# PEER experts of a two-layer decoder: rows gathered token by token, or both tables streamed against a dense gate matrix

## The chip, the core and the metric

The kernel runs on one core of one Trainium2 chip. The metric is the device time of one execution in microseconds, as the median of several runs. The core has TensorE (PE in the profile; PEld are its weight loads), VectorE (DVE), ScalarE (ACT), GpSimd (POOL) and SyncE (SP, which here only issues DMAs), each with its own instruction stream, run in order; semaphores tie the streams together. All numbers are FP32.

## What is computed

Two layers, each a mixer and a PEER channel mixer, over 256 tokens of 1024 features, with a norm behind each part. The mixers (RWKV-7 beside mLSTM in layer 0, forgetting attention in layer 1) are the same in both kernels. The PEER part picks, for every token and each of 8 heads, 16 of 16384 single-neuron experts:

```python
def block(xb):                               # 128 tokens
    T = xb.shape[0]
    q = (xb @ w_q).reshape(T, PEER_HEADS, 2, PEER_DHALF)
    s1 = jnp.einsum('thd,hnd->thn', q[:, :, 0], sub_k1)
    s2 = jnp.einsum('thd,hnd->thn', q[:, :, 1], sub_k2)
    v1, i1 = lax.top_k(s1, K)
    v2, i2 = lax.top_k(s2, K)
    cand = (v1[..., :, None] + v2[..., None, :]).reshape(T, PEER_HEADS, K * K)
    sc, ci = lax.top_k(cand, K)
    e1 = jnp.take_along_axis(i1, ci // K, axis=-1)
    e2 = jnp.take_along_axis(i2, ci % K, axis=-1)
    eid = e1 * PEER_NKEYS + e2               # 128 experts per token
    gate = jax.nn.softmax(sc.astype(jnp.float32), axis=-1).astype(xb.dtype)
    act = jax.nn.gelu(jnp.einsum('td,thkd->thk', xb, u_tab[eid]), approximate=False)
    return jnp.einsum('thk,thkd->td', gate * act, v_tab[eid])
```

`u_tab` and `v_tab` are 16384 x 1024 each, 67 MB, one pair a layer.

## The kernel before

The tokens stand in two blocks of 128 (b = 0, 1), one token to a partition. Every engine's program is written out by hand, and the order of the code is the order of the work; `bank_plan` hands the eight PSUM banks out in that order. Matrices arrive as strips of 256 columns (1 MB) in a ring of three buffers (`wring`), which SP refills as each is used up. A projection is 16 matmuls of 128x128 weights on a strip (L620, `project`); over 256 tokens they are 128x256, over one block 128x128.

The host lays every expert's row of `u` and `v` side by side, 8 KB. For a block, GpSimd gathers for one of the 128 slots at a time the row that each token chose, 1 MB into one of ten ring places (L587). VectorE multiplies the `u` half with the token and sums (L1870, `Stream.dot`), which gives the hidden value of that slot. ScalarE applies Gelu for two slots at once (L1327), multiplies with the gate (L1332) and spreads the weight over a diagonal (L1340, `ident` times a column). TensorE multiplies the diagonal with the `v` half, two matmuls of 128x512, which add up in two banks (L996, `Experts.row`). There are 4 x 128 = 512 such slots in the kernel.

The hand-written order mixes this into all other work: `ex.pairs(...)` on each engine takes the next few slots between the pieces of the following stage. So the experts of layer 0, block 1 run beside layer 1's mixer of block 0, and so on; layer 1 is done block by block and reads its weights twice.

`route` on VectorE (L1796 to L1856) picks the experts of a pair of heads: the best 16 of each half's scores by two rounds of eight, the best 16 of the 256 sums, then indices by comparison with a ramp. ScalarE gives the Exp of the gates (L1366). `Stream.combine` (L1908) adds the sums to the residual, `layer_norm` (L1507, L1510) follows. In layer 1, L1043 and L1046 are the attention logits, L1962 their mask and maximum, L1420 the Exp.

Of the kernel before, what the change touches and what calls it, by code (L numbers as in the profile page):

```python
# [27 lines left out]
U32 = mybir.dt.uint32  # L28
# [46 lines left out]

def later_pairs(g, hook):

    return 1

def tail_pairs(hook):

    return int(hook in (0, 1, 2, 4, 5, 6))

def routed_pairs(g, hook):

    return int((8 * g + hook) % 3 != 2)

def pairs_before_exp(g):

    return sum(routed_pairs(j, i) for j in range(g + 1) for i in range(8 if j < g else 6))

NEW_PAIRS, EARLY_PAIRS = 2, 2
RMS_PAIRS = 2
OUT_PAIRS, NORM_PAIRS = 1, 3
QUERY_PAIRS = 1  # L100

def strip_pairs(i):

    return 1

def attention_pairs(s):

    return 2 if s < STEPS else 0  # L110

def on_vector(n, s):

    return False

def row_orders():

    pe, dve = {}, {}  # L120
    for n in range(2 * NB):
        for s in range(SLOTS):
            rows = dve if on_vector(n, s) else pe
            rows[(n, s)] = len(rows)
    return pe, dve

PE_ROW, DVE_ROW = row_orders()

def rows_before(rows, n):

    return sum(1 for m, _ in rows if m < n)

def gates_before(n, h):

    groups = FIRST_GROUPS if n == 0 else PAIRS
    earlier = len(FIRST_GROUPS) + (n - 1) * GROUPS if n else 0
    return earlier + next(i for i, (h0, h1) in enumerate(groups) if h0 <= h < h1) + 1  # L140

# [26 lines left out]

def attention_plan(b):

    order = []
    for s in range(STEPS + 2):
        if s < STEPS:
            order += [("att", FH * b + 2 * s), ("att", FH * b + 2 * s + 1)]
        if 1 <= s < STEPS + 1:
            order.append(("att_turn", STEPS * b + s - 1))
        if s >= 2 and (s - 2) % 4 == 3:
            order.append(("att_out", 2 * b + (s - 2) // 4))
    return order

NORMS = [(0, 0), (0, 1), (1, 0), (2, 0), (1, 1), (2, 1), (3, 0), (3, 1)]

NORM_LOADS = [sum(NORMS[i][0] != NORMS[i - 1][0] for i in range(1, e + 1)) + 1 for e in range(len(NORMS))]

def bank_plan():
# [12 lines left out]
    plan += [("x_turn", 2), ("peer_q", 2), ("peer_s", 1), ("experts", 2)]  # L200
    for h in range(2, EH):
        plan += [("peer_q", 1)] * (h < EH - 1) + [("peer_s", 1)]
    for b in range(NB):
        plan += [("experts", 2), ("x_turn", 2), ("fox_f", 1), ("fox_qk", 4), ("fox_v", 2), ("fox_og", 2), ("fox_rms", 4)]
        plan += [(name, 1) for name, _ in attention_plan(b)]
        plan += [("o_turn", 2), ("mix_out", 2), ("x_turn", 2)] + [("peer_q", 1), ("peer_s", 1)] * GROUPS
    plan += [("experts", 2)]
# [3 lines left out]
def build(nc, T, out):  # L211
    ROWS, NROWS = parameter_rows()
    ctx = ExitStack()
    with ctx:
# [13 lines left out]
        for name, n in bank_plan():  # L228
            for _ in range(n):
                k = seen.get(name, 0)  # L230
                seen[name] = k + 1
                ticket[(name, k)] = len(order)

                fills[(name, k)] = max(fills.values(), default=0) + (name != "experts")
                order.append((name, k))
# [4 lines left out]
        turn, shared = 0, 8  # L240
        for name, k in order:
            if name == "experts":
                shared, at = 4, 4 + k % 4
            elif name == "att_out":
                at = 3
            elif name in ("att", "att_turn"):
                at = turn % 3
                turn += 1
            else:
                at = turn % shared  # L250
# [22 lines left out]
        iota16 = sb("iota16", [P, TOPK])  # L273
# [16 lines left out]
        acc = masks[:]  # L290
# [20 lines left out]

        def add_strips(w, c0, c1, name, first, per):
# [17 lines left out]
        for b in range(NB):  # L330
            strips.append((T["l1_w_in_rest"].rearrange("p (k n) -> p k n", k=KT), P, "fox_f", b))
            add_strips("l1_w_in", 0, 2 * D, "fox_qk", 4 * b, 0.5)
            add_strips("l1_w_in", 2 * D, 3 * D, "fox_v", 2 * b, 0.5)
            add_strips("l1_w_in", 3 * D, 4 * D, "fox_og", 2 * b, 0.5)
            add_strips("l1_w_out", 0, D, "mix_out", 4 + 2 * b, 0.5)
            add_strips("l1_peer_wq", 0, 2048, "peer_q", EH + 1 + 4 * b, 0.5)
# [52 lines left out]

        ring = [cut(2 * D * place, 2 * D) for place in RING_PLACES]  # L390
        behind = lambda at, n: cut(RING * 2 * D + at, n)
        sc1 = behind(0, 2048).rearrange("p (i n) -> p i n", i=16)
        keyT = behind(4096, 2048).rearrange("p (i n) -> p i n", i=16)
        qT = behind(6144, 4096).rearrange("p (i n) -> p i n", i=16)
        sc = [behind(at, 2048).rearrange("p (i n) -> p i n", i=16) for at in (10240, 2048)]
        cand = behind(12288, 512).rearrange("p (h n) -> p h n", h=2)
        scr = behind(12800, 512)
        onehot = behind(13312, 512).rearrange("p (h k j) -> p h k j", h=2, k=TOPK)
        v16 = behind(13824, 64).rearrange("p (i k) -> p i k", i=4)
        i16f = behind(13888, 64).rearrange("p (h two k) -> p h two k", h=2, two=2)  # L400
        csc = behind(13952, 32).rearrange("p (h k) -> p h k", h=2)
        hilo = behind(13984, 64).rearrange("p (w h k) -> p w h k", w=2, h=2)
        e12 = behind(14048, 64).rearrange("p (w h k) -> p w h k", w=2, h=2)
        eidf = behind(14112, 32)
        gate = behind(14144, NB * SLOTS).rearrange("p (b s) -> p b s", b=NB)
        hid = behind(14400, NB * SLOTS).rearrange("p (b s) -> p b s", b=NB)
        ga = behind(14656, NB * SLOTS).rearrange("p (b s) -> p b s", b=NB)
        gsum = behind(14912, 2 * EH)
        uints = behind(14928, 416).bitcast(U32)
# [3 lines left out]
        eid = uints[:, 160:416].rearrange("p (b s) -> p b s", b=NB)  # L413
        diag = [behind(15360 + j * P, P) if j < 4 else early[:, (j - 4) * P:(j - 3) * P] for j in range(DIAGS)]
        qT1 = behind(6144, 2048).rearrange("p (i n) -> p i n", i=16)

        ogs = behind(6144, D)
        qc = behind(7168, 1024).rearrange("p (t n) -> p t n", t=8)  # L420
        kc = behind(8192, 2048).rearrange("p (t n) -> p t n", t=8)
        fv = behind(2048, 2048).rearrange("p (b n) -> p b n", b=NB)
        SQ = behind(10240, 2048).rearrange("p (t n) -> p t n", t=16)
        lg = behind(10240, 2 * 512).rearrange("p (j q n) -> p j q n", j=2, q=2)
# [1636 lines left out]
```

## Time and profile before

| | |
|---|---|
| runs | 1757.52, 1757.79, 1759.15 us; median 1757.79 |
| span of the profiled execution | 1748.6 us |
| TensorE busy | 1519.2 us, 87% |
| VectorE, ScalarE, GpSimd busy | 61%, 35%, 33% |
| moved by DMA | 638.46 MB, 365 GB/s in the mean |
| chain that ended last | TensorE 55%, DMA 30%, VectorE 7%, ScalarE 5% |

The span is counted from the first to the last instruction of the execution that was profiled; the runs are timed from outside. A matmul's row shows when it passed through the array from its first column to its last, and a stream of them overlaps, so the distance from start to start is the price in a stream, not the mean of one. In this trace a matmul of FP32 stands as two rows and a transpose as one: counts behind an "x" in TensorE's rows are rows, while the pieces of the program's order below count instructions. The program's start shows it, first of TensorE's order before; L645 and L620 are 16 matmuls to a strip of the first projections, and L670 and L677 prepare the recurrence:

```order
L645 MATMUL psum<-xT,wring 128x256 x8
L620 MATMUL psum<-xT,wring 128x256 x104
L670 MATMUL psum<-arena 128x256 x12
L677 MATMUL psum<-arena,pair_ones 128x512 x2
L620 MATMUL psum<-xT,wring 128x256 x64
```

After, the same instructions stand there in the same number (as L624, L599, L649 and L656):

```order
L624 MATMUL psum<-xT,wring 128x256 x8
L599 MATMUL psum<-xT,wring 128x256 x104
L649 MATMUL psum<-arena 128x256 x12
L656 MATMUL psum<-arena,pair_ones 128x512 x2
L599 MATMUL psum<-xT,wring 128x256 x64
```

Nothing moved here; where the order has 104, the chain of waits has 208 rows of L620.

### The profile page before, as it was taken

The page shows a single profiled execution, that of the slowest core. Times are in us where ns is not written, and L with a number is a line of the kernel's source. Part 1 is how long each engine was busy: PE and PEld are TensorE (multiplying, and loading weights), DVE is VectorE, ACT ScalarE, POOL GpSimd, SP SyncE. Part 2 cuts the span into 40 slices and gives each one's busy share as a digit, 9 for nine tenths or more (in the row PEclk, how much of TensorE's full clock was granted, in tenths as well). Part 3 has the DMA queues.
Part 4 walks back from the last instruction along what each step waited for, and adds up shares of the span by engine and source line. Part 5 has one row for each costly group of instructions (what it writes and reads, how often), then busy time and mean ns, then how long its engine had stood idle before and what let it go on. Part 6 is the DMA issues. An engine that isn't in the chain of part 4 may idle for free.

```text
span 1748.6 us, 18660 instructions
## 1 busy us (share of the span) xinstructions
PE 1519.2 (87%) x6028; PEld 906.1 (52%) x6028; DVE 1062.6 (61%) x2507; ACT 605.5 (35%) x1767; POOL 581.8 (33%) x561
## 2 busy tenths in 40 slices
PE   8999998998777779989899879988999978777775
PEld 7789887663222336654457437654557423222222
DVE  1695545677888873335546467655556468864554
ACT  1435312333333332246522332356632333332222
POOL 2000002245444532324332433324442535444331
PEclk9999989999999999999999999999999999999999
DMA  7320216999999999999999999999999999999996
GB/s 254 100 97 26 75 72 262 374 389 427 427 426 427 426 427 422 426 427 427 426 422 425 424 427 424 426 426 427 427 367 424 395 427 427 427 427 427 427 427 266
DMA packets 92929, 638.46 MB, mean 365 GB/s; under 512 B 11168, under 2 KB 13216, under 8 KB 16544
## 3 DMA queue, kind: packets, MB, share of 16 engines
q0 software_dynamic: 73728, 536.90, 73.2%
q1 hardware_dynamic: 19104, 100.35, 14.6%
q8 instruction: 50, 0.82, 0.2%
q14 instruction: 47, 0.39, 0.1%
HBM read 636.17 MB, written 1.05 MB: 364 GB/s over the span
## 4 chain that ended last, share of the span: by engine, by line
PE 55%; DMA 30%; DVE 7%; ACT 5%; issue 2%; POOL 1%; SPq 0%; ACTq 0%; POOLq 0%; DVEq 0%
DMA arena<-l_peer_uv,arena 29%; PE psum L996 25%; PE psum L620 15%; PE psum L977 4%; DVE arena L1870 3%; POOL arena L587 1%; PE psum L731 1%; PE psum L721 1%; PE psum L841 1%; PE psum L730 1%; PE psum L904 1%; PE psum L630 1%; ACT L1327 1%; PE psum L922 1%; ACT early L1340 1%
## 5 line engine op out<-in xcount | busy, mean ns | idle before, releaser
L587 POOL DMA_INDIRECT arena<-l_peer_uv,arena x512 | 568.6, 1111 | 1057.9 <-PE psum L996 828.9
L1870 DVE CUSTOM_DVE_ANT_0 arena<-arena,xres 128x1024 f32<-128x1024 f32 x512 | 619.4, 1223 | 409.9 <-DMA arena<-l_peer_uv,arena 405.3
L996 PE MATMUL psum<-arena 128*128 128x512 f32 x1024 | 477.8, 611 | 93.8 <-ACT arena L1340 93.7
L996 PE MATMUL psum<-arena,early 128*128 128x512 f32 x1024 | 474.4, 608 | 96.5 <-ACT early L1340 87.7
L996 PEld LDWEIGHTS psum<-arena,early 128*128 128x128 f32 x1024 | 188.8, 192 | 355.4 <-issue 209.0
L996 PEld LDWEIGHTS psum<-arena 128*128 128x128 f32 x1024 | 190.3, 194 | 352.2 <-issue 208.3
L620 PE MATMUL psum<-xT,wring 128*128 128x128 f32 (+2 forms) x1664 | 257.8, 314 | 3.1 <-ACT xT L1121 3.0
L620 PEld LDWEIGHTS psum<-xT,wring 128*128 128x128 f32 (+1 forms) x1664 | 236.1, 190 | 35.7 <-issue 12.8
L1327 ACT ACTIVATE arena<-arena 128x2 f32<-128x2 f32 x256 | 52.0, 203 | 579.3 <-DVE arena L1870 579.0
L1121 ACT COPY arena<-psum 64x256 f32<-64x256 f32 (+3 forms) x144 | 62.0, 453 | 226.1 <-PE psum L620 138.1
L1332 ACT ACTIVATE arena<-arena 128x1 f32<-128x1 f32 x512 | 123.4, 287 | 24.1 <-ACT arena L1327 0.4
L1340 ACT ACTIVATE early<-ident,arena 128x128 f32<-128x128 f32 x256 | 86.9, 387 | 0.0
L1340 ACT ACTIVATE arena<-ident,arena 128x128 f32<-128x128 f32 x256 | 86.9, 387 | 0.0
L977 PE MATMUL psum<-wring,xT 128*128 128x256 f32 x256 | 58.0, 380 | 0.0
L977 PEld LDWEIGHTS psum<-wring,xT 128*128 128x128 f32 x256 | 48.4, 190 | 13.9 <-issue 5.7
L1327 ACT ACT_TABLE_LOAD x41 | 52.6, 1283 | 0.7
L1796 DVE MAX8 arena<-arena 128x8 f32<-128x128 f32 (+1 forms) x96 | 26.1, 326 | 33.0 <-ACT arena L1121 32.4
L1870 DVE DVE_READ_ACCUMULATOR2_ANT arena<- 128x1 f32 x512 | 42.2, 82 | 0.0
L1385 ACT ACTIVATE arena<-psum 128x512 f32<-128x512 f32 x8 | 4.8, 597 | 82.4 <-PE psum L620 82.4
L1962 DVE CUSTOM_DVE_ANT_0 arena<-psum,causal_ts 128x128 f32<-128x128 f32 (+1 forms) x32 | 10.2, 355 | 37.8 <-PE psum L1046 33.4
L1800 DVE FIND_INDEX8 arena<-arena 128x8 uint32<-128x128 f32 (+1 forms) x96 | 31.6, 330 | 0.0
L1801 DVE MATCH_REPLACE8 arena<-arena 128x128 f32<-128x128 f32 (+1 forms) x96 | 30.8, 321 | 0.0
(241 smaller groups left out, 1176.4 us busy)
## 6 DMA issues: line engine op xcount, KB each, us to landing
wring<-l_w_in SPq DMA_DIRECT2D x46, 1024.0 KB
wring<-l_peer_wq SPq DMA_DIRECT2D x22, 1024.0 KB
wring<-l_w_out SPq DMA_DIRECT2D x11, 1024.0 KB
arena<-l_peer_uv,arena POOLq DMA_INDIRECT x512
ln_par<-l_ln_g SPq DMA_DIRECT2D x6, 512.0 KB
ln_par<-l_ln_b SPq DMA_DIRECT2D x6, 512.0 KB
arena<-l_peer_keys SPq DMA_DIRECT2D x2, 1024.0 KB, 8.0
arena<-l_peer_wq SPq DMA_DIRECT2D x2, 1024.0 KB, 4.9
```

Source lines behind the costliest of these rows:

```text
L587: pool.indirect_dma_start(out=ring[g % RING], out_offset=None, in_=T[f"l{l}_peer_uv"], in_offset=bass.IndirectOffsetOnAxis(ap=eid[:, b, s: ...
L620: last = mm(ps, w[:, k, c0:c0 + cols], xT[:, k, tok], start=(k == 0), stop=(k == KT - 1))
L977: last = mm(ps[:, i * STRIP:(i + 1) * STRIP], lhs(kt), w[:, kt, :], start=(kt == 0), stop=(kt == KT - 1))
L996: last = mm(self.ps[c], diag[k % DIAGS], ring[g % RING][:, D + c * 512:D + (c + 1) * 512], start=not self.begun, stop=True, skip_group_che ...
L1121: return nc.scalar.copy(out_, in_)
L1327: af(ga[:, self.b, 2 * p:2 * p + 2], hid[:, self.b, 2 * p:2 * p + 2], ACT.Gelu).then_inc(S("gelued"), 1)
L1332: af(w, w, ACT.Copy, scale=gate[:, self.b, s:s + 1]).then_inc(S("weights"), 1)
L1340: af(diag[k % DIAGS], ident[:], ACT.Copy, scale=ga[:, self.b, s:s + 1]).then_inc(S("diags_made"), 1)
L1796: st.then(v.max(vals[:, i, 0:8], src[:, i, :]))
L1800: st.then(v.max_index(idx[:, i, 0:8], vals[:, i, 0:8], src[:, i, :]))
L1801: st.then(v.match_replace(scratch[:, i, :], vals[:, i, 0:8], src[:, i, :], -BIG))
L1870: v.tensor_tensor_reduce(out=u, in0=u, in1=xres[:, self.b, :], scale=1.0, scalar=0.0, op0=ALU.mult, op1=ALU.add, accum_out=hid[:, self.b, ...
```

## The change

The host now lays `u` out in 64 strips of 256 experts, transposed so that features stand on partitions, and `v` in 64 strips of 256 experts with experts on partitions. Both are read whole, once a layer, through `wring`. GpSimd gathers nothing. An expert's number is 128 times its tile (`e1`) plus its partition (`e2`).

- Hidden values: for each strip 16 matmuls of 128x256 give two tiles of 128 experts for all 256 tokens; ScalarE's Gelu puts them into `H` (partition, block, tile, token), which takes 32768 of the arena's columns.
- Gates: the routing leaves tile, partition and gate of each token's 128 choices in `chosen`; three transposes (`turn_choices`) put choices on partitions, tokens on columns. For four tokens, a quad, VectorE makes four one-hots over tiles, times the gate (`gated_hots`), and ScalarE four over partitions (`plain_hots`): the distance |ramp - e2|, then the positive part of one minus it. One matmul of 128x128 a token multiplies the two, which sums the gates into a dense matrix: 64 quads a layer (32 of each block).
- Product: for the tiles that are already in `H`, VectorE multiplies from PSUM (`spread`). For those still to come, ScalarE copies the gates into `H` (`spread_raw`), the Gelu goes to a small buffer (`fresh`) and VectorE multiplies there (`mix_strip`). Both read the bank token by token with a step of 128 elements and write runs of four.
- Sum: 512 matmuls of 128x512, `H` against the strips of `v`, with both blocks' sums open in four banks; the last three strips are held so that block 0 ends first.
- Layer 1's mixer runs over both blocks at once, with the weights of the projections read once, and beside nothing else.

`ITEMS` sets the order: 15 strips, the transposes of block 0, strips 15 to 46 with one quad of block 0 behind each, strip 47, the transposes of block 1, then strips 48 to 62 with two or three quads behind each, strip 63, the sum. The routing of block 1 stands on VectorE among the quads of block 0.

```diff
+TILES = NK
+TABLE_STRIPS = TILES // 2
+QUADS = P // 4
+HELD = 3
+def expert_items():
+    quads_after = {15 + q: [(0, q)] for q in range(QUADS)}
+    left = [(1, q) for q in range(QUADS)]
+    for j in range(48, 63):
+        n = 3 if j in (54, 60) else 2
+        quads_after[j], left = left[:n], left[n:]
...
+    for j in range(TABLE_STRIPS):
+        items.append(("hid", j, 0))
+        if j in (14, 47):
+            items.append(("g_turn", 0 if j == 14 else 1, 0))
+        items += [("gmat", b, q) for b, q in quads_after.get(j, [])]
...
-            pool.indirect_dma_start(out=ring[g % RING], out_offset=None, in_=T[f"l{l}_peer_uv"],
...
+            def spread(l, b, q):                       # TensorE
+                n = (NB * l + b) * QUADS + q
+                ps = claim(pe, "gmat", n).rearrange("p (t n) -> p t n", t=4)
+                pe.wait_ge(S("gated_hots"), n + 1)
+                pe.wait_ge(S("plain_hots"), n + 1)
+                for t in range(4):
+                    last = mm(ps[:, t, :], plain[n % 2][:, t, :], gated[n % 2][:, t, :], start=True, stop=True)
+                done(last, "gmat")
+            def hidden(l, j):
+                w = next_strip(pe)
+                ps = claim(pe, "hid", TABLE_STRIPS * l + j).rearrange("p (i n) -> p i n", i=2)
+                for i in range(2):
+                    last = project(ps[:, i, :], w, P * i, P)
+                done(last, "hid")
+            def weighted_sum(l):
+                sums = [[claim(pe, "experts", 4 * l + 2 * b + c) for c in range(2)] for b in range(NB)]
+                pe.wait_ge(S("gmat_taken"), NB * QUADS * (l + 1))
...
+                    for i in range(2):
+                        for c in range(2):
+                            last = mm(sums[b][c], H[:, b, 2 * j + i, :], flat[:, i * D + c * 512:i * D + (c + 1) * 512],
...
-                    for c in range(2):
-                        last = mm(self.ps[c], diag[k % DIAGS], ring[g % RING][:, D + c * 512:D + (c + 1) * 512],
...
+            def plain_hots(n):                         # ScalarE
+                b, q = n // QUADS % NB, n % QUADS
+                x = plain[n % 2]
+                for t in range(4):
+                    c = 4 * q + t
+                    st.then(af(x[:, t, :], iota[:], ACT.Abs, bias=turned[:, b, 1, c:c + 1], scale=1.0))
+                st.settle()
+                af(x, x, ACT.Relu, bias=ONE, scale=-1.0).then_inc(S("plain_hots"), 1)
+            def spread_raw(l, b, q):
+                n = (NB * l + b) * QUADS + q
+                ps = full(act, "gmat", n).rearrange("p (t n) -> p n t", t=4)
+                i = 2 * AHEAD[(b, q)]
+                copy(H[:, b, i:TILES, 4 * q:4 * q + 4], ps[:, i:TILES, :]).then_inc(S("gmat_raw"), 1)
+                if q < QUADS - 2:
+                    plain_hots(n + 2)
...
+            def gated_hots(n):                         # VectorE
+                b, q = n // QUADS % NB, n % QUADS
+                for t in range(4):
+                    c = 4 * q + t
+                    last = ts(gated[n % 2][:, t, :], iota[:], turned[:, b, 0, c:c + 1], turned[:, b, 2, c:c + 1],
+                              ALU.is_equal, ALU.mult)
+                last.then_inc(S("gated_hots"), 1)
+            def spread(l, b, q):
...
+                x = H[:, b, 0:i, 4 * q:4 * q + 4]
+                dve.wait_ge(S("gmat_raw"), n + 1)
+                taken(tt(x, ps[:, 0:i, :], x, ALU.mult), "gmat")
+                if q < QUADS - 2:
+                    gated_hots(n + 2)
+            def mix_strip(l, j):
...
+                        x = H[:, b, 2 * j:2 * j + 2, 0:n[b]]
+                        last = tt(x, x, fresh[j % 2][:, b, :, 0:n[b]], ALU.mult)
...
-                v.tensor_tensor_reduce(out=u, in0=u, in1=xres[:, self.b, :], scale=1.0, scalar=0.0, op0=ALU.mult,
...
+            experts(0)
+            mixer1()
+            experts(1)
```

What stands on TensorE after the norm of layer 0's mixer, first before, in layer 1's projections, where rows of experts (L996) stand between the strips (L620, L977):

```order
L620 MATMUL psum<-xT,wring 128x128 x16
L996 MATMUL psum<-arena,early 128x512 x4
L620 MATMUL psum<-xT,wring 128x128 x16
L996 MATMUL psum<-arena,early 128x512 x4
L977 MATMUL psum<-wring,xT 128x256 x8
L996 MATMUL psum<-arena,early 128x512 x4
```

And after, around strip 47 of a layer (L599 is now the strip of a table, L970 a quad's product with its one-hots in `masks` or `mrows`, L960 the transposes of the choices):

```order
L599 MATMUL psum<-xT,wring 128x256 x16
L970 MATMUL psum<-mrows 128x128 x4
L599 MATMUL psum<-xT,wring 128x256 x16
L960 MATMUL psum<-ident,arena 128x128 x3
L599 MATMUL psum<-xT,wring 128x256 x16
L970 MATMUL psum<-masks 128x128 x4
L970 MATMUL psum<-mrows 128x128 x4
L599 MATMUL psum<-xT,wring 128x256 x16
```

Rows of experts and projections no longer alternate; strips alternate with quads, one to a strip in block 0 and two or three in block 1.

On ScalarE, before, one pair of slots (Gelu, two weights, two diagonals):

```order
L1327 ACTIVATE arena<-arena 128x2
L1332 ACTIVATE arena<-arena 128x1 x2
L1340 ACTIVATE arena<-ident,arena 128x128 x2
L1327 ACTIVATE arena<-arena 128x2
L1332 ACTIVATE arena<-arena 128x1 x2
```

And after, the quads behind one strip of block 1 (L1373 and L1375 are the Gelu's pieces, L1174 the copy of gates into `H`, L1396 the distance, L1398 the positive part):

```order
L1373 ACTIVATE mrows<-psum 128x256
L1373 ACTIVATE mrows<-psum 128x2x8
L1375 ACTIVATE arena<-psum 128x2x120
L1174 COPY arena<-psum 128x28x4
L1396 ACTIVATE masks<-iota,arena 128x128 x4
L1398 ACTIVATE masks<-masks,cexp 128x512
L1174 COPY arena<-psum 128x28x4
L1396 ACTIVATE mrows<-iota,arena 128x128 x4
L1398 ACTIVATE mrows<-mrows,cexp 128x512
```

The one-hots of a quad stand behind the copy of the quad two before it, and no load of a table stands in the piece.

## Rows read from the trace of the kernel before

**Rows 1.** Page, part 1: busy us (share of the span) xinstructions.

```profile
PE 1519.2 (87%) x6028; PEld 906.1 (52%) x6028; DVE 1062.6 (61%) x2507; ACT 605.5 (35%) x1767; POOL 581.8 (33%) x561
```

**Rows 2.** Busy time by stretch: stretch, its us, each engine (instructions), PEclk, DMA share, GB/s.

```profile
12.00:57.00 45.00, 45.00 (x210) 39.60 (x210) 6.50 (x15) 8.50 (x14) 0.31 (x2) 1.00 0.63 224
...
430.00:600.00 170.00, 126.05 (x273) 48.87 (x272) 143.78 (x419) 54.32 (x182) 76.35 (x70) 1.00 1.01 427
```

**Rows 3.** Page, part 3, the queue of the gathers: packets, MB, share of 16 engines.

```profile
q0 software_dynamic: 73728, 536.90, 73.2%
```

**Rows 4.** Chain that ended last, in order of time: start us, us, what.

```profile
12.65 44.91 PE psum L620 x208
...
408.05 16.08 DMA arena<-l_peer_uv,arena
...
515.19 18.02 DMA arena<-l_peer_uv,arena
```

**Rows 5.** DMA issues: KB each, median us from issue to landing.

```profile
arena<-l_peer_keys SPq DMA_DIRECT2D x2, 1024.0 KB, 8.0
arena<-l_peer_wq SPq DMA_DIRECT2D x2, 1024.0 KB, 4.9
...
xres<-x SPq DMA_DIRECT2D x1, 1024.0 KB, 12.0
```

**Rows 6.** TensorE in order of time, 395 to 410 and 1320 to 1345: start us, us.

```profile
397.32 7.03 PE L996 MATMUL psum<-arena,early 128*128 128x512 f32 x16
404.18 3.60 PE L996 MATMUL psum<-arena 128*128 128x512 f32 x8
...
1323.07 3.74 PE L620 MATMUL psum<-xT,wring 128*128 128x128 f32 x32
1326.64 3.60 PE L996 MATMUL psum<-arena 128*128 128x512 f32 x8
```

**Rows 7.** TensorE in order of time, where the first queries of layer 0 begin.

```profile
288.55 8.84 PE L620 MATMUL psum<-xT,arena 128*128 128x128 f32 x64 [0.73 <-ACT xT L1121]
297.23 7.07 PE L620 MATMUL psum<-xT,wring 128*128 128x256 f32 x32
```

**Rows 8.** ScalarE's groups by line and shape: busy us, mean ns of one | idle before.

```profile
L1340 ACT ACTIVATE early<-ident,arena 128x128 f32<-128x128 f32 x256 | 86.9, 387 | 0.0
...
L1121 ACT COPY arena<-psum 128x512 f32<-128x512 f32 x52 | 29.8, 588 | 200.1 <-PE psum L620 134.2 <-PE psum L977 37.3 <-PE psum L922 12.7
L1366 ACT ACT_TABLE_LOAD x17 | 21.8, 1283 | 0.3
...
L1121 ACT COPY arena<-psum 128x256 f32<-128x256 f32 x48 | 16.8, 369 | 11.3 <-PE psum L922 6.2 <-PE psum L620 3.9 <-PE psum L630 0.9
...
L1408 ACT ACTIVATE arena<-psum,cexp 128x512 f32<-128x512 f32 x8 | 4.8, 681 | 0.0
```

**Rows 9.** VectorE's groups by line and shape, columns as in rows 8.

```profile
L1695 DVE TENSOR_TENSOR arena<-arena,psum 128x512 f32<-128x512 f32 x16 | 10.8, 672 | 0.0
...
L1847 DVE TENSOR_TENSOR arena<-arena 128x256 f32<-128x256 f32 x4 | 1.7, 424 | 0.1
...
L1591 DVE TENSOR_SCALAR arena<-arena,pars 128x256 f32<-128x256 f32 x4 | 1.1, 349 | 0.0
```

**Rows 10.** VectorE's routing lines with their shapes together, the largest and the smallest group.

```profile
L1800 DVE FIND_INDEX8 arena<-arena 128x8 uint32<-128x128 f32 (+1 forms) x96 | 31.6, 330 | 0.0
...
L1855 DVE RECIPROCAL arena<-arena 128x2 f32<-128x2 f32 (+1 forms) x17 | 2.8, 166 | 0.6
```

**Rows 11.** All engines in order of time, one step of attention in block 0.

```profile
790.86 0.49 PE L1043 MATMUL psum<-arena 64*128 64x128 f32 x4
...
792.63 0.19 ACT L1420 ACTIVATION_READ_ACCUMULATOR arena<-arena,mrows 128x1 f32 x1
```

**Rows 12.** VectorE in order of time, behind the last matmul.

```profile
1738.96 1.28 DVE L1908 SCALAR_TENSOR_TENSOR xres<-xres,psum 128x512 f32<-128x512 f32 x2 [4.89 <-PE psum L996]
...
1743.36 1.28 DVE L1510 SCALAR_TENSOR_TENSOR xres<-xres,lnrs,ln_par 128x1024 f32<-128x1024 f32 x1
```

More of the change, by code:

```diff
@@ L128 @@
[L128 to L133 removed]
+TILES = NK
[8 more added lines that the diff above has]
+        quads_after[j], left = left[:n], left[n:]
+    assert not left
+    items = []
+    for j in range(TABLE_STRIPS):
[3 more added lines that the diff above has]
+        items += [("gmat", b, q) for b, q in quads_after.get(j, [])]
+    return items
@@ new lines, with strips_ahead, spread_tokens @@
+ITEMS = expert_items()
+def strips_ahead():
+    ahead, n = {}, 0
+    for kind, b, q in ITEMS:
+        if kind == "hid":
+            n += 1
+        elif kind == "gmat":
+            ahead[(b, q)] = n
+    return ahead
+AHEAD = strips_ahead()
+assert 0 < min(AHEAD.values()) and max(AHEAD.values()) < TABLE_STRIPS
+def spread_tokens(j, b):
+    return 4 * sum(AHEAD[(b, q)] <= j for q in range(QUADS))
+FIRST_MIXED = min(j for j in range(TABLE_STRIPS) if spread_tokens(j, 0) or spread_tokens(j, 1))
@@ L310, in build, with add_tables @@
         strips = []
+        def add_tables(l):
+            for j in range(TABLE_STRIPS):
+                strips.append((T[f"l{l}_peer_u"][j].rearrange("p (k n) -> p k n", k=KT), STRIP, "hid", TABLE_STRIPS * l + j))
+            for j in range(TABLE_STRIPS):
+                last = j == TABLE_STRIPS - 1
+                strips.append((T[f"l{l}_peer_v"][j].rearrange("p (k n) -> p k n", k=KT), STRIP, "experts" if last else "table",
+                               4 * l + 3 if last else (TABLE_STRIPS - 1) * l + j))
         def add_strips(w, c0, c1, name, first, per):
@@ L1037, in mixer1, with attention @@
+            def attention(b, beside):
                 w = P * (b + 1)
@@ new lines, in experts, with exps @@
+            def experts(l):
+                first = [(h0, h1) for h0, h1 in (FIRST_GROUPS[1:] if l == 0 else PAIRS)]
+                second = list(PAIRS)
+                def exps(groups, b, n):
+                    for _ in range(n):
+                        gate_exp(NB * l + b, *groups.pop(0))
+                exps(first, 0, exps_after_strip(l, -1))
+                for kind, j, q in ITEMS:
+                    if kind == "hid":
+                        hidden(l, j)
+                        exps(first, 0, exps_after_strip(l, j))
+                    elif kind == "g_turn":
+                        take_choices(l, j)
+                    else:
+                        spread_raw(l, j, q)
+                        if (j, q) in [(0, n) for n in QUADS_BEFORE_EXP]:
+                            exps(second, 1, 1)
+                assert not first and not second
@@ new lines, in route, with combine @@
+                        go(v.tensor_reduce(chosen[:, b, w, slots], onehot[:, hs].rearrange("p h k j -> p (h k) j"),
+                                           AX_X, ALU.add))
+                    if g:
+                        normalise(*groups[g - 1])
+                normalise(*groups[-1])
+            def combine(l, b):
+                for c, x in enumerate(halves(b)):
+                    k = 4 * l + 2 * b + c
+                    taken(stt(x, x, ALPHA, full(dve, "experts", k), ALU.mult, ALU.add), "experts")
+                    dve.wait_ge(S("experts_taken"), k + 1)
+                    half_stats(b, c)
+                layer_norm(2 + 4 * l + b, 2)
```

912 lines of the change are left out of this document (421 added, 491 removed).

## The prediction

> **What bounds the kernel now.** I read the share of busy time first, then the busy time by stretch, then the chain. TensorE is busy for 87% of the span [rows 1], but that is no bound throughout: from 430 to 600 it works 126 us of 170, while the DMA engines are full at 427 GB/s [rows 2]. The queue of gathers alone carries 536.9 MB [rows 3]; at 427 GB/s that is 1257 us, and layer 1's weights share the engines. The chain agrees: between rows of L996 it lies on a gather for 16 to 18 us at a time [rows 4]. What matters for the change is that under this long transfer TensorE does the mixer of layer 1, the queries and the products of L996 all at once. The profiled execution spans 1748.6 us, the median of the runs is 1757.8; I carry the 9.2 us between them over.
>
> **What the change removes.** 512 gathers, 512 dot products, 512 diagonals and 1024 matmuls at L996. Each layer streams both tables instead: 128 strips of 1 MB, 268 MB in all for two layers, 629 us at 427 GB/s. So DMA stops being the bound. But the products are now with all 16384 experts, where before they were with a token's 128, and they stand on TensorE: 64 strips of 16 matmuls, 64 quads of 4 and 512 products a layer. And nothing of them lies beside the mixer of layer 1 any more: the stages follow one another on TensorE, and I sum them there.
>
> **Prices on TensorE.** They come from starts, and from counts of matmuls in the program's order, since each stands as two rows. 104 matmuls of 128x256 fill 44.91 us as 208 rows [rows 4]: 432 ns each, 6.91 us for a strip of 16. Sixteen rows, that is eight matmuls, of 128x512 begin at 397.32 and the next at 404.18 [rows 6]: 858 ns. Sixteen matmuls of 128x128 (32 rows) from 1323.07 to 1326.64 [rows 6]: 223 ns. All this stood at a granted clock of 1.00, the 2.4 GHz level [rows 2].
>
> **Ahead of the experts: 346 us.** Mixer 0 stays. In the trace the first query strip of both blocks starts at 297.23, 32 rows in 7.07 us [rows 7]. From there six strips (41.5) and 28 score matmuls (6.2) follow, without rows of L996 between, and 1 us of waits: 346.
>
> **One layer of experts: 943 us.**
> (a) Strips 0 to 14: 15 x 6.91 = 103.7. ScalarE's Gelu of 128x512 hides (588 ns for a copy of that shape [rows 8]). VectorE routes block 0 meanwhile: the routing lines sum to 270.8 us for 16 pairs of heads, of which [rows 10] are the largest and the smallest of 20 groups; 16.9 a pair, so four pairs end some 50 us before the transposes at 450. Transposes of the choices and the first one-hots cost 0.7 for each block: 1.4.
> (b) 32 strips with one quad of block 0 each: TensorE 6.91 + 4 x 0.223 = 7.80, or 249.6. ScalarE per quad: four Abs of 128x128 by L1340 (387 ns for the first; 86.9 us for 256 in pairs leave 290 for a second [rows 8]) 1.26, 0.1 until the last is through, and a Relu of 128x512 by L1408 (681 [rows 8]): 2.0. The copy of its part of the quad, 260 elements, 0.40 (369 and 588 ns for 256 and 512 [rows 8]); the Gelu in three pieces 0.85; Exps of the other block's routing with their table loads (1283 ns [rows 8]) 0.35 on average: 3.6 of 7.80, hidden. VectorE per quad: four one-hots 0.95 (by L1591's 349 ns for 256 columns [rows 9], less for 128), product 0.42 and mixing 0.29 (by L1847's 424 for 256 [rows 9]): 1.66; 32 of them and four pairs of routing are 121 of 249.6, hidden. Without TensorE's cover, ScalarE's 3.6 would be the pace.
> (c) Strip 47 is 6.9. Then 15 strips, 32 quads of block 1, and the last strip: 15 x 6.91 + 32 x 0.89 + 6.91 = 139.1. ScalarE needs 1 + 4 + 15 x 0.85 + 32 x 0.21 + 30 x 2.0 = 84.5, VectorE about 62, both hidden in the mean. But a third quad behind one strip (there are two such) waits for its one-hot, which is started only behind the copy of the first: 2 x 1.6 = 3.2. So the distance-and-positive-part form costs next to nothing here. The order has no table load between Gelu, Abs and Relu.
> (d) The sum: 512 x 0.858 = 439.3.
> 103.7 + 1.4 + 249.6 + 6.9 + 139.1 + 3.2 + 439.3 = 943, twice 1886. Ends per layer: 935 with all waits gone, 975 if ScalarE and VectorE cost a wait of 1 us at half of the strips.
>
> **Mixer of layer 1, now bare: 290 us.** Before it lay under the gathers. Combine, norm, transposes and 40 half-width matmuls: 10.9 a block, 21.8 (block 0's sum ends early, so the second norm hides). Fourteen strips: 96.8. Sigmoid, Ln and Exp with table loads behind the last: 14. Attention: a step runs from its first matmul at 790.86 to the second Exp's sum at 792.63 [rows 11], 2.0 us, two in flight; I take 1.6 a step in block 0 and 3.0 with twice the keys, ten each, four output strips of half width (13.8), and 6 of turns and gate products: 66. Output of block 1 (13.8), turns (6.8) and eight query groups of 32 x 0.223 with a copy and scores behind (8.8 each, 70.4): 91. 21.8 + 96.8 + 14 + 66 + 91 = 290; ends 265 and 315, since the overlap of ScalarE's gaps is not in the trace. **The end: 9.7**, as from 1738.96, through the norm that begins at 1743.36 [rows 12], to the span's 1748.6, with block 0's combine ahead of it.
>
> 346 + 1886 + 290 + 9.7 = 2532, and 9.2: **2541 us**, 45% slower. With all gaps gone (layers 935, mixer 265) it would be 2500.
>
> **A rule on the price.** By [rows 4] 208 rows take 44.91 us, 216 ns a row; that a matmul is two of them is read from the order. 
>
> **Rivals.**
> 1. Faster than before: a row is a matmul, and a strip costs 3.46 us. Then a layer's strips take 51.9, the quads of block 0 go at 4.2 each (ScalarE's 3.6 and VectorE's routing nearly bind: 134), ScalarE sets (c) at 88, the sum is 220: 499 with the 5 of strip 47 and transposes. Ahead 322, mixer 188, end 10.5: 322 + 998 + 188 + 10.5 + 9.2, some 1526 to 1528. For it: rows by themselves read so. Against it: the order has 112 matmuls of 128x256 in the first stream, not 208 of L620 alone, and a pair of slots at L996 is four matmuls in the order and eight rows of 3.6 us in the trace [rows 6]. The point from which it decides: of my sum some 2170 us go by TensorE's price, and the loss of 783 is undone when that price falls to 0.64 of mine, 4.4 us a strip.
> 2. The clock is not held. Before, the granted clock is 1.00 where TensorE is busy throughout from 12 to 57 [rows 2], the longest such stretch that I read; after, it is busy without a gap for 400 us at a time. If the grant fell to 0.9 in the mean, 1886 and 250 of the mixer would grow by 11%: about 2775. Against: no loss appears in the densest stretch.
> 3. Reading the gates with a step of 128 elements and writing runs of four is slow on VectorE and ScalarE. No row shows that form; contiguous 128x512 from PSUM takes 672 ns [rows 9]. Up to six times that price stays under 7.80 a strip in (b); at eight times the product alone is 3.4, VectorE with routing leads, and (b) and (c) grow by 29 a layer or more: 2600 to 2720.
> 4. A strip comes late. A buffer is refilled when its strip is used up, so a strip takes the larger of 6.91 and (6.91 + L)/3, where L is the time from issue to landing: L would have to pass 13.8, where loads of 1 MB landed in 4.9, 8.0 and 12.0 [rows 5]. At L = 16, 0.73 more for each of 256: 2728.
>
> **How the numbers follow.** My own case with the ends of its terms spans 2495 (layers 935, mixer 265) to 2640 (layers 975, mixer 315, rounded up): 0.83. Rival 2: 0.08. Rivals 3 and 4 beyond the range: 0.05. Below 2495 but slower: 0.02. Rival 1: 0.02. The range holds 8 in 10 and a little more without the rivals: 2495 to 2640. Faster by over 0.2% (about what a measurement of this kernel can tell from no change) 0.02, within it 0.00, slower 0.98.
>
> **What would show it.** Right: TensorE busy for over 95% of each layer's experts, strips of 6.91 us in (a), pairs of rows of L997 every 0.858; ScalarE and VectorE idle for over half of (b); DMA near 150 GB/s in the strips (1 MB in 6.91 us); mixer of layer 1 between 265 and 315 with idle TensorE in attention. Wrong: strips of 3.5 us, a granted clock below 1.00 in the sum, waits of TensorE on the strips or on the one-hots beyond 3 us a layer, a quad's product above 1 us.

## The result, and the profile after

The changed kernel takes 2550.24 us in the median (2549.74 to 2551.47), the kernel before 1757.65: 1.4513 times as long, with a 95% interval of 1.448 to 1.4546. The forecast was 2541, with a range of 2495 to 2640.

The page of the changed kernel, first its busy times, then its DMA queue (the gathers of [rows 3] are gone), then the DMA issue of one of the two tables:

```profile
PE 2482.9 (97%) x10968; PEld 1818.2 (71%) x10968; DVE 689.6 (27%) x2228; ACT 583.6 (23%) x1507; POOL 13.3 (1%) x49
...
q1 hardware_dynamic: 52048, 349.40, 39.7%
...
wring<-l_peer_u SPq DMA_DIRECT2D x128, 1024.0 KB, 4.9
```

In [rows 1] TensorE was busy for 87% and every other engine between 33 and 61%; now TensorE holds 97% and no other engine that computes exceeds 27%. The DMA engines are at two fifths, where [rows 2] had them full. VectorE went from 1062.6 to 689.6 us of work and GpSimd from 581.8 to 13.3: all of that was saved, and none of it was what the time now depends on.

Busy time by stretch. Columns: stretch, its us, then PE, PEld, DVE, ACT, POOL (instructions), granted clock, DMA share, GB/s. The rows are, in order: all ahead of the experts; layer 0's strips 0 to 14 with the turn, (a); its strips with quads of block 0, (b); strip 47; block 1's quads and the last strip, (c); the sum, (d); layer 1's mixer in four pieces (norms with the first strips, other strips and pair sums, attention, output and queries); the sum of layer 1; the end.

```profile
0.00:346.10 346.10, 328.52 (x2140) 291.97 (x2141) 182.98 (x423) 102.91 (x210) 13.32 (x49) 0.96 0.30 103
346.10:450.00 103.90, 103.90 (x485) 91.45 (x485) 35.07 (x156) 20.23 (x29) 0.00 (x0) 1.00 0.44 151
450.00:699.60 249.60, 249.60 (x1283) 223.17 (x1281) 107.93 (x417) 107.50 (x301) 0.00 (x0) 1.00 0.39 135
699.60:706.90 7.30, 7.30 (x38) 6.42 (x37) 0.97 (x2) 0.50 (x3) 0.00 (x0) 1.00 0.41 145
706.90:853.40 146.50, 141.37 (x770) 127.53 (x769) 61.38 (x190) 77.46 (x241) 0.00 (x0) 0.99 0.34 116
853.40:1293.10 439.70, 439.70 (x1027) 194.72 (x1027) 6.36 (x10) 2.24 (x4) 0.00 (x0) 1.00 0.45 153
1293.10:1355.90 62.80, 61.35 (x368) 55.94 (x367) 6.03 (x9) 11.20 (x23) 0.00 (x0) 1.00 0.45 156
1355.90:1425.90 70.00, 62.34 (x275) 51.53 (x274) 6.02 (x10) 22.80 (x34) 0.00 (x0) 0.98 0.47 165
1425.90:1490.00 64.10, 57.72 (x344) 48.65 (x345) 29.66 (x99) 18.28 (x68) 0.00 (x0) 0.79 0.18 66
1490.00:1593.40 103.40, 90.80 (x667) 85.44 (x667) 35.67 (x129) 12.31 (x22) 0.00 (x0) 0.93 0.50 185
...
2099.20:2538.80 439.60, 439.60 (x1025) 194.36 (x1023) 6.37 (x10) 2.24 (x4) 0.00 (x0) 1.00 0.44 152
2538.80:2547.90 9.10, 0.02 (x1) 0.00 (x0) 5.60 (x8) 0.29 (x1) 0.00 (x0) 0.69 0.14 58
```

In (a), (b) and (d) TensorE is busy without any gap at a granted clock of 1.00, the 2.4 GHz level, while in (b) VectorE and ScalarE each work 108 of 250 us. These three stages are 1586 of the 2548 us in both layers together. The DMA engines bring 151 GB/s in (a): 1 MB in 6.9 us.

TensorE in order of time (start us, us, rows; idle before and its releaser in brackets), around the first quads of block 1 and at the start of the sum in layer 0, and last the first quad of block 1 in layer 1:

```profile
716.26 2.05 PE L970 MATMUL psum<-masks 128*128 128x128 f32 x8 [2.28 <-issue]
718.10 1.77 PE L970 MATMUL psum<-mrows 128*128 128x128 f32 x8
719.71 7.07 PE L599 MATMUL psum<-xT,wring 128*128 128x256 f32 x32
726.62 1.05 PE L970 MATMUL psum<-masks 128*128 128x128 f32 x8
...
773.47 1.13 PE L970 MATMUL psum<-masks 128*128 128x128 f32 x8 [1.44 <-ACT masks L1398]
...
828.17 1.13 PE L970 MATMUL psum<-mrows 128*128 128x128 f32 x8 [1.41 <-DVE mrows L1919]
...
853.43 439.63 PE L997 MATMUL psum<-wring,arena 128*128 128x512 f32 x1024
...
1963.48 1.13 PE L970 MATMUL psum<-masks 128*128 128x128 f32 x8 [2.28 <-issue]
```

A strip is 32 rows from 719.71 to 726.62, 6.91 us; the sum's 1024 rows are 512 matmuls of the program in 439.6. Only three places of a layer's experts make TensorE wait: the turn of block 1, and the third quad behind a strip, twice. Behind the wait of 2.28 the two quads take 2.05 and 1.77 where the others take 1.05: the granted clock had fallen (its row stands with the clock below). In layer 1 the same wait of 2.28 stands at the same place, and the two quads behind it take 1.13 each, so the length of a wait alone does not decide.

### The profile page after: what moved, and what is told of

The parts are those of the page before. It is cut to its first block, busy times and chain, and to the rows that moved or that the text cites. A ratio compares the mean times of both kernels' runs of the same rounds, so it can differ in the third digit from the quotient of the medians.

```text
span 2547.9 us, 27073 instructions
## 1 busy us (share of the span) xinstructions
PE 2482.9 (97%) x10968; PEld 1818.2 (71%) x10968; DVE 689.6 (27%) x2228; ACT 583.6 (23%) x1507; POOL 13.3 (1%) x49
## 3 DMA queue, kind: packets, MB, share of 16 engines
q8 instruction: 88, 1.44, 0.2%
HBM read 348.33 MB, written 1.05 MB: 137 GB/s over the span
## 4 chain that ended last, share of the span: by engine, by line
PE 96%; DVE 2%; ACT 1%; DMA 1%; issue 0%; SPq 0%; DVEq 0%
PE psum L599 45%; PE psum L997 34%; PE psum L970 4%; PE psum L1062 2%; PE psum L710 1%; PE psum L700 1%; PE psum L901 1%; PE psum L820 1%; PE psum L1097 1%; PE psum L709 1%; PE psum L883 1%; PE psum L609 1%; PE psum L1154 0%; PE psum L1131 0%; PE psum L952 0%
## 5 line engine op out<-in xcount | busy, mean ns | idle before, releaser
L599 PE MATMUL psum<-xT,wring 128*128 128x256 f32 (+1 forms) x5568 | 1157.5, 368 | 4.1 <-ACT xT L1174 2.8
L599 PEld LDWEIGHTS psum<-xT,wring 128*128 128x128 f32 x5568 | 1000.6, 191 | 128.2 <-ACT xT L1174 4.1
L997 PE MATMUL psum<-wring,arena 128*128 128x512 f32 x2048 | 879.3, 592 | 0.0
L997 PEld LDWEIGHTS psum<-wring,arena 128*128 128x128 f32 x2048 | 389.1, 190 | 489.0 <-issue 488.9
L1174 ACT COPY arena<-psum 128x512 f32<-128x512 f32 (+20 forms) x253 | 89.1, 363 | 197.0 <-PE psum L599 127.2
L1396 ACT ACTIVATE masks<-iota,arena 128x128 f32<-128x128 f32 x256 | 81.8, 393 | 0.0
L1396 ACT ACTIVATE mrows<-iota,arena 128x128 f32<-128x128 f32 x256 | 81.7, 392 | 0.0
L1919 DVE TENSOR_SCALAR masks<-iota,arena 128x128 f32<-128x128 f32 x256 | 70.9, 340 | 30.3 <-ACT arena L1174 30.3
L970 PE MATMUL psum<-masks 128*128 128x128 f32 x512 | 68.7, 278 | 7.4 <-issue 4.6
L970 PEld LDWEIGHTS psum<-masks 128*128 128x128 f32 x512 | 66.8, 194 | 11.0 <-issue 8.5
L970 PE MATMUL psum<-mrows 128*128 128x128 f32 x512 | 68.5, 277 | 2.8 <-DVE mrows L1919 2.8
L1919 DVE TENSOR_SCALAR mrows<-iota,arena 128x128 f32<-128x128 f32 x256 | 70.8, 340 | 0.0
L970 PEld LDWEIGHTS psum<-mrows 128*128 128x128 f32 x512 | 66.5, 194 | 5.5 <-issue 3.1
L1373 ACT ACTIVATE early<-psum 128x256 f32<-128x256 f32 (+20 forms) x62 | 17.4, 305 | 206.5 <-PE psum L599 206.5
L1373 ACT ACTIVATE mrows<-psum 128x256 f32<-128x256 f32 (+8 forms) x64 | 18.0, 307 | 195.7 <-PE psum L599 195.7
```

Of the source, the lines that this page charges most:

```text
L599: last = mm(ps, w[:, k, c0:c0 + cols], xT[:, k, tok], start=(k == 0), stop=(k == KT - 1))
L970: last = mm(ps[:, t, :], plain[n % 2][:, t, :], gated[n % 2][:, t, :], start=True, stop=True)
L997: last = mm(sums[b][c], H[:, b, 2 * j + i, :], flat[:, i * D + c * 512:i * D + (c + 1) * 512], start=(j == 0 and i == 0), stop=(j == TABLE ...
L1174: return nc.scalar.copy(out_, in_)
L1373: last = af(fresh[j % 2][:, b, :, 0:n], ps[:, b, :, 0:n], ACT.Gelu)
L1396: st.then(af(x[:, t, :], iota[:], ACT.Abs, bias=turned[:, b, 1, c:c + 1], scale=1.0))
```

## The experiments

Unless it says otherwise, each kernel is the changed one with the one edit shown. The time of a run with several timings is a median, and ratios are against the kernel before.

### Half of the matmuls

```diff
-                    last = project(ps[:, i, :], w, P * i, P)
+                    for k in range(KT // 2):
+                        last = mm(ps[:, i, :], w[:, k, P * i:P * i + P], xT[:, k, :], start=(k == 0), stop=(k == KT // 2 - 1))
...
-                            last = mm(sums[b][c], H[:, b, 2 * j + i, :], flat[:, i * D + c * 512:i * D + (c + 1) * 512],
+                            last = mm(sums[b][c][:, 0:256], H[:, b, 2 * j + i, :], flat[:, i * D + c * 512:i * D + c * 512 + 256],
```

> Every expert strip does half of its TensorE work: the hidden values sum over 512 of the 1024 features, the sums make 256 of every 512 columns; the rest is left out, all 128 strips a layer are still loaded, and gates and one-hots stay whole. If TensorE's price per FP32 matmul made the loss, a strip falls from 6.91 to 3.46 us: (a) 104 to 52, (b) to 32 x 4.35 = 139, (c) to ScalarE's 84.5 and a strip, 88, the sum from 439.6 to 220, a layer from 947 to 507 with the turns, and the time to about 1670 us. If the loss is in the loads or in the reads with a step, the strips stay near 6.9 us and the time stays above 2400.

1689.6 us, a ratio of 0.9618 (0.9582 to 0.9654), 20 above the 1670 expected. Busy time by stretch, columns as above, for (a), (b), (c) and the sum of layer 0:

```profile
350.70:402.80 52.10, 52.10 (x245) 45.85 (x244) 35.08 (x156) 20.18 (x29) 0.00 (x0) 1.00 0.83 295
402.80:544.00 141.20, 141.20 (x781) 127.75 (x780) 108.06 (x419) 106.62 (x302) 0.00 (x0) 1.00 0.70 244
...
548.80:638.00 89.20, 82.99 (x499) 76.10 (x498) 60.95 (x189) 74.34 (x231) 0.00 (x0) 0.98 0.51 182
638.00:863.00 225.00, 222.09 (x1026) 194.20 (x1024) 5.72 (x10) 2.24 (x4) 0.00 (x0) 1.00 0.84 297
```

52 for 104, 141 for 250, 225 for 440: the time goes with the number of matmuls and their width, and the layer takes 512 us for 947. The loads, of the same size as before, now come at 295 GB/s and still keep up; only in the sum does TensorE wait for strips, by 2.8 of the 5 us that it takes above half. So neither the stream of tables nor the reads with a step made the loss. It also shows what would be next: at half the price of a matmul, three quarters of the cover in (b) are used up (VectorE and ScalarE 108 and 107 of 141), and in (c) TensorE waits for the one-hots.

### Only the upper halves of the words

```diff
+BF16 = mybir.dt.bfloat16
+def hi(x):
+    return x.bitcast(BF16)[:, 1::2]
...
+                        last = mm(ps[:, i, :], hi(w[:, k, P * i:P * i + P]), hi(xT[:, k, :]), start=(k == 0), stop=(k == KT - 1))
...
+                            last = mm(sums[b][c], hi(H[:, b, 2 * j + i, :]),
+                                      hi(flat[:, i * D + c * 512:i * D + (c + 1) * 512]),
```

> The expert matmuls read only the upper 16 bits of each FP32 word (as bf16, with a step of two), of tables, activations and hidden values; the lower halves are left out, everything else is FP32 as before. No row so far has the price of such a matmul: it lies between nothing and FP32's. If it is a quarter of FP32's, or less, the strips are bound by the loads: 1 MB at the 427 GB/s of the kernel before are 2.46 us, so (a) 37, (b) 32 x 3.6 to 4.2 by ScalarE and VectorE = 115 to 134, (c) 88, the sum 157, a layer 400 to 425, the time 1460 to 1510 and below the kernel before. At half of FP32's price, about 1670. If loads through three buffers land late (12 us from issue to landing) a strip takes 4.6 and the time is about 1750 or more.

1536.09 us (1520.96 to 1542.47), 0.8726 of the kernel before (0.8665 to 0.8787). It is faster than both kernels, at a lower precision of the expert products, and 26 us above the 1510 that ended the expectation for a small price. TensorE's first strips of layer 0 and the end of its sum, in order of time:

```profile
351.25 5.60 PE L982 MATMUL psum<-xT,wring 128*128 128x256 bf16 x48
358.18 1.99 PE L982 MATMUL psum<-xT,wring 128*128 128x256 bf16 x16 [1.33 <-DMA wring<-l_peer_u]
...
774.88 1.89 PE L1001 MATMUL psum<-wring,arena 128*128 128x512 bf16 x4 [5.68 <-DMA wring<-l_peer_v]
777.00 3.65 PE L1001 MATMUL psum<-wring,arena 128*128 128x512 bf16 x11 [0.23 <-issue]
```

And busy time by stretch, roughly (a), (b) with strip 47, (c), and most of the sum:

```profile
351.20:395.00 43.80, 32.19 (x255) 24.32 (x255) 35.65 (x159) 21.88 (x35) 0.00 (x0) 0.96 0.92 353
395.00:512.00 117.00, 94.62 (x796) 80.28 (x793) 106.21 (x424) 105.91 (x313) 0.00 (x0) 0.99 0.86 317
512.00:592.40 80.40, 66.86 (x511) 57.07 (x512) 59.49 (x186) 71.04 (x227) 0.00 (x0) 0.95 0.56 201
592.40:771.50 179.10, 120.86 (x471) 43.65 (x480) 0.00 (x0) 0.00 (x0) 0.00 (x0) 0.97 0.95 361
```

A matmul now stands as one row, 48 for three strips, and costs 5.60 / 48 = 117 ns where the FP32 one costs 432. TensorE waits for strips, and the loads set (a) and the sum, as was expected of the case with a small price. But in the stretch of the sum they reach 361 GB/s with 95% of their engines' time, not the 427 of [rows 2]. From its first matmul at 587.3 to its end at 780.7 the sum takes 193 us, and 202 in layer 1, where the expectation had 157; that is what it missed most. By the busy time, (b) is held by VectorE, ScalarE and the loads together, (c) by ScalarE. The Trainium skill, FP8 and Floating Point Precision, TensorE Precision Notes, has bf16 operands raised to the array's own format and true FP32 taken in four passes; the ratio of the two prices here, 432 to 117, is 3.7, near those four.

### The plain one-hots on VectorE

```diff
-                    st.then(af(x[:, t, :], iota[:], ACT.Abs, bias=turned[:, b, 1, c:c + 1], scale=1.0))
-                st.settle()
-                af(x, x, ACT.Relu, bias=ONE, scale=-1.0).then_inc(S("plain_hots"), 1)
...
                 last.then_inc(S("gated_hots"), 1)
+                for t in range(4):
+                    c = 4 * q + t
+                    last = ts(plain[n % 2][:, t, :], iota[:], turned[:, b, 1, c:c + 1], None, ALU.is_equal)
+                last.then_inc(S("plain_hots"), 1)
```

> The plain one-hots are made by VectorE with one comparison each, not by ScalarE as distance and positive part. If TensorE covers both engines, nothing: within 0.2% of 2550. VectorE does 0.9 us more a quad (four instructions), 150 of the 250 us in (b) and 91 of 147 in (c); the two waits at a third quad a layer may grow from 1.4 to 2.5 us, 5 us in all at most. If VectorE were near its limit, or its reads with a step cost it the cover, 20 us or more slower.

2561.43 us, 11 more than the changed kernel: a small miss. Nothing happens in (b), as expected. In (c) of layer 0, TensorE in order of time:

```profile
716.77 2.04 PE L970 MATMUL psum<-masks 128*128 128x128 f32 x8 [3.11 <-DVE masks L1907]
...
720.42 8.19 PE L599 MATMUL psum<-xT,wring 128*128 128x256 f32 x32
...
775.94 1.13 PE L970 MATMUL psum<-masks 128*128 128x128 f32 x8 [2.08 <-DVE masks L1907]
776.91 8.76 PE L599 MATMUL psum<-xT,wring 128*128 128x256 f32 x32
...
833.16 1.13 PE L970 MATMUL psum<-mrows 128*128 128x128 f32 x8 [2.24 <-DVE mrows L1907]
```

The three waits grow by 2.3 us (3.11, 2.08 and 2.24 for 2.28, 1.44 and 1.41), which the expectation had nearly right for two of them. But the strips behind two of them take 8.19 and 8.76 where 7.07 is usual, because the granted clock falls (0.80 from 776.9 to 785.5). That is another 2.8. Behind the wait of 2.24 the strip takes the usual 7.07; in layer 1 it is the other way round, 7.07 behind 2.08 and 8.76 behind 2.24, and the strip after the turn takes 9.17. From the turn of block 1 to the sum, the kernel loses 5.3 us in layer 0 and 7.7 in layer 1.

### The one-hots made twice on ScalarE

```diff
+                for twice in range(2):
                     for t in range(4):
                         c = 4 * q + t
                         st.then(af(x[:, t, :], iota[:], ACT.Abs, bias=turned[:, b, 1, c:c + 1], scale=1.0))
                     st.settle()
+                    if not twice:
+                        st.then(af(x, x, ACT.Relu, bias=ONE, scale=-1.0))
+                        st.settle()
```

> ScalarE makes every quad's plain one-hots twice, four distances and a positive part more a quad (2.0 us by its rows, 2.1 with the waits between). If TensorE covers it: nothing in (b), where ScalarE then works some 5.6 us of 7.80 a quad; in (c) 77 + 30 x 2.1 = 140 of 147 us, so the waits at a third quad grow by about 2 us each and ScalarE nearly leads: 3 to 15 us a layer, 2556 to 2580 in all. If ScalarE were on the path already, 60 quads x 2.1 x 2 = 250 us more, 2800.

2575.06 us, 25 more, inside the expectation for covered work; 250 would have been added to a path. Of TensorE's waits, the rows with the one-hots (us in total, times, longest):

```profile
PE psum L970 <- issue: 8.1, 2, 4.0
...
PE psum L970 <- ACT masks L1402: 7.1, 2, 3.6
PE psum L970 <- ACT mrows L1402: 7.1, 2, 3.5
```

They grow from 10.3 us to 22.3 in both layers together, each at the places named above; the strips behind them, at the lower clock, take part of the rest (7.71, 8.91 and 8.21 us in layer 0 for 7.07). So in the FP32 kernel either engine's way of making one-hots matters by 11 to 25 us of 2550 only.

### The same one-hots without TensorE's cover

This is the upper-halves kernel with the edit of the kernel with plain one-hots on VectorE.

> The upper-halves kernel with the plain one-hots made by VectorE; lower halves of the expert operands are left out. Here ScalarE and VectorE work 106 of the 117 us in (b) and 71 and 60 of the 80 in (c), so there is no cover. VectorE gains four instructions a quad, by its rows of 275 ns some 1.0 us: (b) 106 + 30 = 136 to 145, (c) 60 + 32 = 92 or more; 30 to 45 us a layer, 1596 to 1626. The same edit costs 11 us in the FP32 kernel. If ScalarE alone sets the pace of both stages, the edit frees it and the time falls below 1536.

1597.74 us, 62 more than the upper halves alone, where the same edit cost the FP32 kernel 11. Busy time by stretch, first most of (b), then its end with most of (c):

```profile
400.00:520.00 120.00, 88.46 (x703) 73.41 (x702) 118.42 (x503) 43.63 (x131) 0.00 (x0) 0.97 0.73 265
520.00:610.00 90.00, 66.64 (x519) 56.92 (x519) 83.99 (x321) 18.89 (x81) 0.00 (x0) 0.96 0.53 193
```

VectorE has no time left while ScalarE is idle for most of it. Distance and positive part on ScalarE, then, are worth 62 us of 1598, but only once a matmul costs a quarter.

### TensorE kept busy through one wait

```diff
+                idle = claim(pe, "att", 0)[:, 0:P]
+                for i in range(32):
+                    mm(idle, ident[:], pair_ones[:], start=True, stop=True)
                 pe.wait_ge(S("qk_normed"), 8)
```

> TensorE does 32 matmuls of 128x128 that nobody reads (32 x 0.223 = 7.1 us) in its wait of 7.7 us ahead of layer 1's attention. In the trace the granted clock falls to the 1.2 GHz level behind that wait, steps of block 0 start 2.5 us apart. If the wait brought the clock down, it stays at 1.00 longer and the steps go at 1.6 to 2.0 us, which gives back 4 to 8 us: 2542 to 2546. If the steps are bound by ScalarE and VectorE, or the clock falls in the attention anyway, within 2 us of 2550.

2540.07 us (2537.36 to 2543.32), 10 less than the changed kernel and 2 below the range expected. The changed kernel first, attention of block 0, TensorE in order of time, two of its steps:

```profile
1425.88 0.80 PE L1131 MATMUL psum<-arena 64*128 64x128 f32 x4 [7.66 <-DVE arena L1991]
...
1431.54 0.80 PE L1131 MATMUL psum<-arena 64*128 64x128 f32 x4
...
1434.06 0.80 PE L1131 MATMUL psum<-arena 64*128 64x128 f32 x4
...
1446.41 1.23 PE L1131 MATMUL psum<-arena 64*128 64x256 f32 x4
```

And with the busy gap, where the filler stands at L1071 and the step's first matmul at L1134:

```profile
1414.40 7.31 PE L1071 MATMUL psum<-pair_ones,ident 128*128 128x128 f32 x64
1422.22 0.49 PE L1134 MATMUL psum<-arena 64*128 64x128 f32 x4 [0.51 <-DVE arena L1994]
...
1427.41 0.49 PE L1134 MATMUL psum<-arena 64*128 64x128 f32 x4
1428.82 0.49 PE L1134 MATMUL psum<-arena 64*128 64x128 f32 x4
...
1435.46 0.70 PE L1134 MATMUL psum<-arena 64*128 64x256 f32 x4
```

A step takes 2.52 us behind the idle wait, and 1.41 behind a busy one; all of block 0, 20.5 and 13.2. The granted clock in the changed kernel is 0.50 in the stretch from 1430 to 1445, the 1.2 GHz level; with the busy gap it is 1.00 from 1422 to 1440. The data come no earlier (14.69 us from the pair sums to the first step in both). So to the wait of 7.7 us the slow steps behind it had added another 7; with 1.7 in block 1's part they are the 8.9 by which the whole mixer is shorter, 291.4 us for 300.3. The rest of the 10 lies outside the mixer and is not explained by the filler.

### Both gains together

The upper halves with the busy gap.

> The upper-halves kernel with the busy gap of the experiment before it, in which TensorE works through its wait ahead of layer 1's attention; lower halves of the expert operands are left out as there. If the two gains are separate, 10 us less than the 1536 of the upper halves: 1526. If the slower clock in other places of this kernel (0.95 in the mean) costs more than that place, less than 5 us.

1528.57 us, 0.8685 of the kernel before (0.8634 to 0.8736). Against the upper halves alone that is 7.5 less, but their intervals overlap (0.8665 to 0.8787). The traces show the gain at its place: block 0 of attention takes 13.2 us (914.61 to 927.85), where the upper halves alone took 20.5 (915.78 to 936.29). That the whole 10 us add up is likely and not shown.

## Why the prediction came out

The span is 2547.9 us against a sum of 2531.7, 16 too little, of some 800 that the change added. The step that carried the case is the price of an FP32 matmul, read from starts and from counts in the program's order. It held wherever it was used: 6.91 a strip, 439.6 for 512 matmuls of the sum, 249.6 for (b) to the tenth. Halving the matmuls moved the time as that price says (1690 us for an expected 1670), and so the first rival, in which a row is a matmul, falls: its trace would have had 128 strips at 3.46.

- **Ahead of the experts:** 346.1, forecast 346.
- **One layer:** 947.0 and 945.4, forecast 943. (a), (b) and (d) hit. Strip 47 with (c) took 153.8 and 152.3 where 6.9, 0.7, 139.1 and 3.2 had been forecast. The third quads cost 2.85 for the 3.2. The turn of block 1 was mis-sized: 2.28 of wait, and in layer 0 another 1.7 of quads at the lower clock, for 0.7. With it two of the prediction's own signs of being wrong came up, though small: waits on the one-hots of 5.1 us a layer, where it had named 3, and two quads of 1.8 and 1.6 us by their starts, where it had named 1.
- **Covers:** right. ScalarE worked 107.5 us in (b), 3.4 a quad for 3.6, and 77.5 in (c) for 84.5; VectorE 107.9 and 61.4 for 121 and 62. Doubling ScalarE's one-hots cost 25 us and not 250.
- **The mixer of layer 1:** 300.3, forecast 290. The norms with their half-width matmuls (21.4), the strips (96.7) and the gap ahead of attention (14.7) came as forecast. Attention took 64.1 for 66, which is luck: there are eight steps a block and not ten, and those of block 0 took 2.52 for 1.6, because the clock had fallen. So block 0 took 20.5 for 16, block 1 with output and turns 43.6 for 49.8, and the two errors nearly cancel. The output with the queries took 103.4 for 91, the term that missed most. Groups start 8.98 apart where 8.8 was forecast, the two behind a norm take 11.4 and 10.9 (with the clock down at their start), and waits on two loads (1.3 each) and on the second norm (2.5) had been left out.
- **The clock:** rival 2 looked for it in the wrong place. In the dense stretches, up to 440 us, it stayed at 1.00. It fell behind waits. The kernel before had such waits too: ahead of its attention TensorE idled 4.58 us, and the eight rows of L996 behind that took 6.31 us where 3.60 to 3.70 is usual; the attention itself came behind them, at the full clock.

That place in the kernel before, TensorE in order of time:

```profile
784.62 6.31 PE L996 MATMUL psum<-arena 128*128 128x512 f32 x8 [4.58 <-ACT arena L1340]
```

The granted clock (the column before the DMA share) of the changed kernel behind three such waits, the turn of block 1, the start of attention, and the norm ahead of the queries:

```profile
715.50:719.70 4.20, 3.44 (x16) 3.47 (x17) 2.65 (x10) 1.35 (x5) 0.00 (x0) 0.59 0.53 218
...
1430.00:1445.00 15.00, 15.00 (x85) 13.00 (x81) 7.14 (x34) 5.27 (x24) 0.00 (x0) 0.50 0.00 1
...
1492.90:1499.00 6.10, 6.06 (x33) 6.06 (x34) 0.00 (x0) 0.00 (x0) 0.00 (x0) 0.60 0.00 0
```

- **The end:** 9.1 for 9.7. **The carry-over:** the prediction added 9.2 between the profiled execution and the median; it is 2.3 here. By luck this error hides 7 of the 16 us, which is why the total is off by 9 only.
- **Reads with a step:** no penalty on VectorE. Its product of 504 elements, with a step of 128 in PSUM and runs of four, takes 678 ns (the row below); 512 contiguous ones took 672 in [rows 9]. **Late strips:** none; the tables landed in 4.9 us in the median.

VectorE's product of a quad in its largest shape (busy us, mean ns of one, idle before):

```profile
L1939 DVE TENSOR_TENSOR arena<-psum,arena 128x504 f32<-128x504 f32 x4 | 2.7, 678 | 0.0
```

The Trainium skill, Advanced Engine Details and Errata, Memory Cachelines, wants every two consecutive elements in PSUM side by side for best throughput. The reads here stand 128 elements apart, and VectorE's row shows no loss by it.

What the DMA gave is real: 55% of the bytes, and engines at two fifths of their time. It was paid for with 16384 experts for every token in place of 128, on an engine that needs 432 ns for 128 weights' columns by 256 tokens. In the kernel before, that work did not exist and the mixer of layer 1 lay under the gathers.

## What to carry to other kernels

Before trading gathers for a dense product, price the product in the form that it will run in: count instructions in the program and take the distance of starts in a long stream of the same type, since one instruction can stand as two rows. A stage that covers others at a high price stops covering them when the price falls, and only then does it matter which engine does the small work: the same edit cost 11 us here and 62 there. Where stages are strung bare on one engine, a wait can cost as much again in what runs at a lower clock behind it (7.7 us idle and 7 more in the steps of attention), so it pays to look at the granted clock there and not only at the idle time.

## What the runs showed of the hardware

Three things had not been expected. TensorE's granted clock fell behind short waits, and not by their length alone: behind the same wait of 2.28 us a quad took 2.05 us in layer 0 of the changed kernel and 1.13 in layer 1, and behind waits of 1.4 it took 1.13 in both. Behind 7.7 us idle in attention the granted clock was 0.50 for a whole stretch of 15 us in which the engine was busy throughout; filling that one wait with 7.3 us of unused matmuls made the mixer 8.9 us shorter. A matmul can take the upper halves of FP32 words in place, as bf16 with a step of two, at 117 ns for 128x256, so that a table in FP32 needs no conversion. And streaming through three buffers reached 361 GB/s, at 95% of the DMA engines' time, where the indirect gathers had moved 427 at 101% [rows 2].
